# Differential attention on one core: the subtraction of the second softmax moves to GpSimd, with one more step of lag and scores over row halves

## The chip, the cores and the metric

The kernel runs on 1 core of one Trainium2 chip, as one program. The metric is device time in microseconds (us): the median over the runs of the kernel. One more execution was profiled; its trace gives the start and the duration of every instruction on TensorE (PE, with its weight loads as PEld), VectorE (DVE), ScalarE (ACT), GpSimd (POOL) and the DMA queue of SyncE (SP).

## The reference, cut to what matters

The kernel computes five blocks on 512 tokens of width 1024. The last block's mixer is a differential attention with 8 heads. Each head has two components of width 64 in its queries and keys (together 128 rows of a tile) and one value of width 128. In outline:

```
for head in 8:                      # q, k after a partial rotary embedding
    p0 = softmax(mask(q[:, 0:64]   @ k[:, 0:64].T)   * 64**-0.5)
    p1 = softmax(mask(q[:, 64:128] @ k[:, 64:128].T) * 64**-0.5)
    out = (p0 - lambda * p1) @ v          # then an RMS norm over the 128 columns
```

The kernel leaves p0 without its divisor, since the norm that follows removes a factor per row (it scales the norm's epsilon by it). It forms e0 + share * e1, where e0 and e1 are the two exponentials, share = lam * sum(e0) / sum(e1), and lam holds the negative factor.

## The kernel before, in words

Everything is float32. There is no planner: each engine has its own instruction list, written out by hand, and semaphores between them. An engine works strictly in the order of its list, so that list and the waits in it set the order of the work.

The stretch in question is `diff_attention`, which stands once in the list of TensorE, ScalarE and VectorE. It goes over 32 units `DF_UNITS` = (head, i): query tile i (128 rows) of a head against keys 0 to (i + 1) * 128, so that a head has units of width w = 128, 256, 384 and 512. In step s, TensorE makes the two score products of unit s (L1091; three banks in turn), transposes the finished probabilities of unit s - 2 with a product by the identity (L1098) and multiplies the transposed ones of unit s - 3 by the values (L1108). VectorE adds the mask, scales and takes the row minimum in one custom instruction for each component (L2262), then handles unit s - 1: the reciprocal of the second sum (L2270), the share (L2271), and the subtraction in one scalar_tensor_tensor (L2272), and copies out the product of unit s - 4 (L2277). ScalarE makes the exponentials with their sums (L1648) and copies the transposed probabilities to SBUF (L1642). Once in four units come the squares (L1576) and the sums (L993) for the norm.

The components share a tile, so before the change GpSimd makes two copies of each key tile while the input projection runs: one with rows 64 to 127 zeroed, one (`df_k`) with rows 0 to 63 zeroed (L736, L739). A score product thus runs over 128 rows of which 64 give nothing.

GpSimd's main work elsewhere is the low part of every weight slot (`low`, L638) and of the normed inputs (`input_low`, L673). In the attention itself it has nothing to do before the change. Its gated convolution in the first block (L692 to L703) runs beside an attention whose VectorE step has the form of L2262.

The probabilities live in `df_p`, three buffers in turn; a VectorE score step of unit s waits until unit s - 3 has been transposed.

Of the kernel before, what the change touches and what calls it, by code (L numbers as in the profile page):

```python
# [16 lines left out]
P = 128  # L17
# [213 lines left out]
def program(nc, xT, wstream, ada, cond, cols, kept, bigc, layerc, pos, yT, parts):  # L231
    slots_total = stream_length(parts)
    ctx = ExitStack()
    with ctx:
# [96 lines left out]
        df_k = place("df_k", [P, 8, S], F32, big + 33 * S)  # L331
        df_p = [place(f"df_p{r}", [P, 2, S], F32, big + 12288 + r * 1024) for r in range(3)]
        df_pt = [place(f"df_pt{r}", [P, S], F32, big + 12288 + 3072 + r * S) for r in range(2)]
# [19 lines left out]
        def col(name, j=0, n=1):  # L353
# [12 lines left out]
        df_min = [small[:, 2 * r:2 * r + 2] for r in range(3)]  # L366
        df_first = small[:, 18:50]
        df_second = [small[:, 6 + r:7 + r] for r in range(3)]
        df_share = [small[:, 12 + r:13 + r] for r in range(3)]
# [31 lines left out]
                 "hg_pv", "hg_out", "gate_kept", "swa_zero", "df_moved", "df_keys", "df_ms", "lam_in", "lam_exp", "stored", "act_chain", "dve_chain"]  # L401
# [62 lines left out]

        def df_keys_of(hd, c):

            return df_k[:, hd, :] if c else proj[:, 8 + hd, :]
# [167 lines left out]
        def _(pool):  # L635
# [72 lines left out]

            first_slot = 0
            for at, part in enumerate(parts):  # L710
                tiles, values = IN_PROJ[part]
                inputs = len(tiles) + len(values) + n_gates(part) + (8 if part == "first" else 0)
                if part == "first":
                    n.add(part=DT)
                    low_to(inputs + LEAD)
                    gated_convolution()
                else:
                    if part in (1, 3):
                        low_to(first_slot - 3 * DT + LEAD)
# [40 lines left out]
        def _(pe):  # L760
# [320 lines left out]
            def diff_attention():  # L1081
                a, g, items = n["att"], n["att_g"], out_norms(3)
                for step in range(len(DF_UNITS) + 3):
                    if step < len(DF_UNITS):
                        hd, i = DF_UNITS[step]
                        w = (i + 1) * P
                        for c in range(2):
                            wait(pe, sm.att_ready, a + 2 * step + c - 2 if 2 * step + c >= 3 else 0)
                            if i + c == 0:
                                pe.wait_ge(sm.df_keys, hd + 1)  # L1090
                            mm(bank[1 + (2 * step + c) % 3][:, 0:w], proj[:, hd, i * P:(i + 1) * P],  # L1091
                               df_keys_of(hd, c)[:, 0:w], start=True, stop=True).then_inc(sm.att_scores, 1)
                    if 2 <= step <= len(DF_UNITS) + 1:
                        u = step - 2
                        pe.wait_ge(sm.att_normed, u + 1)
                        wait(pe, sm.att_copied, a + u - 1 if u >= 2 else 0)
                        for t in range(DF_UNITS[u][1] + 1):
                            op = turn(bank[4 + u % 2][:, t * P:(t + 1) * P], df_p[u % 3][:, 0, t * P:(t + 1) * P], ident)  # L1098
                        op.then_inc(sm.att_turned, 1)
                    if step >= 3:  # L1100
                        u = step - 3
                        hd, i = DF_UNITS[u]
                        pe.wait_ge(sm.att_copied, a + u + 1)
                        wait(pe, sm.att_out, g + u - 1 if u >= 2 else 0)
                        if step == len(DF_UNITS) + 2:
# [5 lines left out]
                    if step >= 10 and step % 4 == 2 and step < len(DF_UNITS):  # L1111
                        group_sum(3, items, (step - 10) // 4)
                    if step == len(DF_UNITS) + 1:
# [343 lines left out]
        def _(act):  # L1457
# [176 lines left out]
            def diff_attention():  # L1634
                a, items = n["att"], out_norms(3)
                for step in range(len(DF_UNITS) + 2):
                    if step >= 2:
                        u = step - 2
# [4 lines left out]
                    if step < len(DF_UNITS):  # L1643
                        w, r = (DF_UNITS[step][1] + 1) * P, step % 3
# [5 lines left out]
                    if 8 <= step <= 28 and step % 4 == 0 or step == 32:  # L1650
                        act.wait_ge(sm.att_out, n["out"] + step - 4)
                        group_squares(3, items, step // 4 - 2)
                    if step == 31:
                        group_root(3, items, 0)
# [310 lines left out]
        def _(dve):  # L1965
# [288 lines left out]
            def diff_attention():  # L2254
                a, g, items = n["att"], n["att_g"], out_norms(3)
                for step in range(len(DF_UNITS) + 4):
                    if step < len(DF_UNITS):
                        w, r = (DF_UNITS[step][1] + 1) * P, step % 3
                        for c in range(2):
                            dve.wait_ge(sm.att_scores, a + 2 * step + c + 1)  # L2260
                            wait(dve, sm.att_turned, a + step - 2 if step >= 3 else 0)
# [11 lines left out]
                    if step >= 4:  # L2273
                        u = step - 4
# [3 lines left out]
                    if step == len(DF_UNITS) - 1:  # L2278
                        df_mean_squares(items, 0)
                    elif step == len(DF_UNITS):  # L2280
                        group_inverse(3, items, 0)
                    elif step == len(DF_UNITS) + 2:
                        group_norm(items, 0, NORM_SPREAD[3])
# [604 lines left out]
```

## Time and profile before

| | us |
|---|---|
| median of 3 runs | 3251.23 |
| fastest and slowest of them | 3250.7, 3254.67 |
| profiled execution, its own time | 3254.1 |
| span of its trace, first to last instruction | 3252.3 |
| busy in the span: TensorE, VectorE, ScalarE, GpSimd | 3187.6, 1535.7, 1225.4, 1461.1 |
| mean granted TensorE clock, 1 = full speed | 0.998 |

The busy times are sums of the durations of an engine's instructions. TensorE's matmuls are pipelined and their ends are modelled, so that neighbours overlap by a little in the trace; for TensorE the distance between starts says more than the durations. A row with an x and a number has merged that many instructions. A float32 product shows as two passes in the trace (x2), a transpose as one. Times in windows and timelines count from the start of the span.

### The profile page before, as it was taken

How to read it: one execution, taken by the hardware profiler on the slowest of the kernel's cores; microseconds unless marked ns; L12 is line 12 of the kernel's file. 1: busy time of each engine (PE TensorE's matmuls, PEld its weight loads, DVE VectorE, ACT ScalarE, POOL GpSimd, SP SyncE). 2: the span in 40 equal slices, each digit the busy share in tenths (PEclk: the TensorE clock that was granted, in tenths of full speed). 3: DMA queues.
4: the chain of work that ended last, by engine and by line, in shares of the span. 5: the costliest groups of instructions: out<-in, count | busy, mean ns of one | idle time of the engine just before them, and what ended most of it. 6: DMA issues, size and time to landing. Idle time of an engine off the chain costs nothing. (4 is left out here: it accounts for less than half of the span.)

```text
span 3252.3 us, 45243 instructions
## 1 busy us (share of the span) xinstructions
PE 3187.6 (98%) x16411; PEld 2572.6 (79%) x16411; DVE 1535.7 (47%) x2615; ACT 1225.4 (38%) x1935; POOL 1461.1 (45%) x717
## 2 busy tenths in 40 slices
PE   8999999999999999999999999999999999999998
PEld 6876788888777888788788878777888887778886
DVE  2353355501146556367655334556556354742223
ACT  3365333322345332445533243335332243553322
POOL 3540554454345445433544454446444463254442
PEclk9999999999999999999999999999999999999999
DMA  4300155532214554221555323113555322023331
GB/s 162 118 32 1 66 197 190 207 109 91 76 61 156 193 200 152 84 72 40 178 190 209 127 90 99 54 41 130 205 194 173 104 91 72 15 90 97 97 104 65
DMA packets 103117, 376.28 MB, mean 116 GB/s; under 512 B 11456, under 2 KB 11584, under 8 KB 102848
## 3 DMA queue, kind: packets, MB, share of 16 engines
q1 hardware_dynamic: 102816, 373.86, 34.1%
q8 instruction: 91, 1.49, 0.2%
q0 software_dynamic: 160, 0.52, 0.1%
q14 instruction: 50, 0.41, 0.0%
HBM read 372.24 MB, written 2.10 MB: 115 GB/s over the span
## 5 line engine op out<-in xcount | busy, mean ns | idle before, releaser
L638 POOL TENSOR_TENSOR w_lo<-raw,w_hi 128x1024 fp32r<-128x1024 f32 x494 | 1206.3, 2447 | 1372.6 <-ACT w_hi L1473 1372.4
L1473 ACT ACTIVATE w_hi<-raw 128x1024 fp32r<-128x1024 f32 x501 | 527.3, 1058 | 1174.5 <-PE bank L772 1013.9
L770 PE MATMUL bank<-h_hi,w_hi 128*128 128x512 f32 x2280 | 889.4, 390 | 0.2 <-DVE layer_const L2684 0.2
L772 PE MATMUL bank<-h_hi,w_lo 128*128 128x512 f32 x2280 | 887.1, 389 | 0.0
L771 PE MATMUL bank<-h_lo,w_hi 128*128 128x512 f32 x2280 | 887.0, 389 | 0.0
L770 PEld LDWEIGHTS bank<-h_hi,w_hi 128*128 128x128 f32 x2280 | 427.9, 188 | 91.3 <-issue 2.6
L772 PEld LDWEIGHTS bank<-h_hi,w_lo 128*128 128x128 f32 x2280 | 427.9, 188 | 89.3
L771 PEld LDWEIGHTS bank<-h_lo,w_hi 128*128 128x128 f32 x2280 | 427.9, 188 | 89.3 <-issue 1.0
L2671 DVE CUSTOM_DVE_ANT_0 ada_raw<-ada_raw,cond_row 128x1024 f32<-128x1024 f32 x192 | 317.4, 1656 | 273.6 <-DMA ada_raw<-ada 263.9
L770 PE MATMUL bank<-hid_hi,w_hi 128*128 128x512 f32 x880 | 344.0, 391 | 0.0
L772 PE MATMUL bank<-hid_hi,w_lo 128*128 128x512 f32 x880 | 342.4, 389 | 0.0
L771 PE MATMUL bank<-hid_lo,w_hi 128*128 128x512 f32 x880 | 342.4, 389 | 0.0
L2687 DVE TENSOR_TENSOR hid_lo<-layer_const,hid_hi 128x512 f32 (+1 forms) x110 | 223.5, 2032 | 108.7 <-ACT hid_hi L1853 108.7
L771 PEld LDWEIGHTS bank<-hid_lo,w_hi 128*128 128x128 f32 x880 | 165.2, 188 | 35.3 <-issue 1.0
L770 PEld LDWEIGHTS bank<-hid_hi,w_hi 128*128 128x128 f32 x880 | 165.2, 188 | 35.0 <-issue 1.0
L772 PEld LDWEIGHTS bank<-hid_hi,w_lo 128*128 128x128 f32 x880 | 165.2, 188 | 34.4
L673 POOL TENSOR_TENSOR h_lo<-proj,h_hi 128x512 fp32r<-128x512 f32 x40 | 55.6, 1405 | 302.9 <-ACT h_hi L1505 302.7
L1848 ACT ACTIVATE layer_const<-bank 128x512 f32<-128x512 f32 x110 | 65.9, 599 | 311.5 <-PE bank L772 307.3
L2110 DVE SCALAR_TENSOR_TENSOR x<-bank,mod,x 128x512 f32<-128x512 f32 x64 | 48.0, 750 | 263.9 <-PE bank L772 255.4
L2684 DVE TENSOR_TENSOR layer_const<-bank,layer_const 128x512 f32<-128x512 f32 x110 | 75.9, 690 | 200.0 <-PE bank L772 162.3
L868 PE MATMUL bank<-h_hi,w_hi 128*128 128x512 f32 x336 | 134.2, 399 | 1.5 <-ACT h_hi L1505 1.0
L869 PE MATMUL bank<-h_hi,w_lo 128*128 128x512 f32 x336 | 131.2, 391 | 0.0
(420 smaller groups left out, 3930.1 us busy)
## 6 DMA issues: line engine op xcount, KB each, us to landing
raw<-weights SPq DMA_DIRECT2D x501, 512.0 KB, 3.6
ada_raw<-ada SPq DMA_DIRECT2D x192, 512.0 KB, 4.4
layer_const<-layer_const SPq DMA_DIRECT2D x5, 512.0 KB, 3.6
x<-x_t SPq DMA_DIRECT2D x1, 2048.0 KB, 7.9
cond_row<-cond SPq DMA_DIRECT2D x4, 512.0 KB, 4.5
y_t<-x SPq DMA_DIRECT2D x8, 256.0 KB, 2.0
tables<-big_const SPq DMA_DIRECT2D x1, 768.0 KB, 7.0
cols<-columns SPq DMA_DIRECT2D x1, 569.5 KB, 8.8
```

Of the source, the lines that this page charges most:

```text
L638: nc.gpsimd.tensor_tensor(w_lo[k % RING][:, :, :], raw[k % RING][:, :, :], w_hi[k % RING][:, :, :].bitcast(F32), ALU.subtract).then_inc(sm ...
L673: nc.gpsimd.tensor_tensor(h_lo[:, c, :], tile(c), h_hi[:, c, :].bitcast(F32), ALU.subtract).then_inc(sm.part_lo, 1)
L770: mm(out, w_hi[r][:, at, :], hi, start=first and at == 0, stop=False)
L771: mm(out, w_hi[r][:, at, :], lo, start=False, stop=False)
L772: op = mm(out, w_lo[r][:, at, :], hi, start=False, stop=last and at == len(pairs) - 1)
L868: mm(out, w_hi[r][:, c, :], h_hi[:, c, :], start=c == 0, stop=False)
L869: mm(out, w_lo[r][:, c, :], h_hi[:, c, :], start=False, stop=False)
L1473: fn(w_hi[t % RING][:, :, :], raw[t % RING][:, :, :], ACT.Copy).then_inc(sm.hi_done, 1)
L1848: fn(sil[q % 2], bank[(mt + 2 * q) % 4][:, :], ACT.Silu).then_inc(sm.sil_done, 1)
L2671: v.tensor_tensor_reduce(w, w, cond_row[:, :], 1.0, 0.0, ALU.mult, ALU.add, ada_part[:, kc:kc + 1]).then_inc(sm.ada_used, 1)
L2684: v.tensor_tensor(sil[q % 2], bank[(mt + 2 * q + 1) % 4][:, :], sil[q % 2], ALU.mult).then_inc(sm.lin_free, 2)
L2687: v.tensor_tensor(hid_lo[:, q + 4 * i, :], sil[q % 2], hid_hi[:, q + 4 * i, :].bitcast(F32), ALU.subtract).then_inc(sm.part_lo, 1)
```

## The change

- GpSimd gets `diff_differences`: for every unit it waits for VectorE's reciprocal (`df_inv`), forms the share (128x1), multiplies e1 by it (width w) and adds the result to e0 (width w), with a wait on its own last instruction between the three. It stands in GpSimd's list after the weight slots up to the fourth of the output projection and before the low parts of the normed input.
- VectorE keeps the reciprocal and loses the share and the subtraction.
- The two score products take rows 0 to 63 and 64 to 127 of the same tiles, in place of 128 rows with zeroed keys. They are issued after one common wait. The key copies, `df_k` and their semaphores go.
- The transposes lag by three steps (before: two), the value products by four, the copies out by five. `df_p` gets a fourth buffer, with the columns for minima, sums and shares; `df_pt` moves to the room of `df_k`. The squares, the root and the sums of the norm shift by one step.

The diff, cut to its core:

```diff
-        df_k = place("df_k", [P, 8, S], F32, big + 33 * S)
-        df_p = [place(f"df_p{r}", [P, 2, S], F32, big + 12288 + r * 1024) for r in range(3)]
-        df_pt = [place(f"df_pt{r}", [P, S], F32, big + 12288 + 3072 + r * S) for r in range(2)]
+        df_p = [place(f"df_p{r}", [P, 2, S], F32, big + 12288 + r * 1024) for r in range(4)]
+        df_pt = [place(f"df_pt{r}", [P, S], F32, big + (33 + r) * S) for r in range(2)]
...
+            def diff_differences():
+                g = nc.gpsimd
+                for u in range(len(DF_UNITS)):
+                    w, r = (DF_UNITS[u][1] + 1) * P, u % 4
+                    p0, p1, share = df_p[r][:, 0, 0:w], df_p[r][:, 1, 0:w], df_share[r]
+                    pool.wait_ge(sm.df_inv, u + 1)
+                    g.tensor_scalar(share, share, df_first[:, u:u + 1], lam, ALU.mult, ALU.mult).then_inc(sm.df_scaled, 1)
+                    pool.wait_ge(sm.df_scaled, 2 * u + 1)
+                    g.tensor_scalar(p1, p1, share, None, ALU.mult).then_inc(sm.df_scaled, 1)
+                    pool.wait_ge(sm.df_scaled, 2 * u + 2)
+                    g.tensor_tensor(p0, p0, p1, ALU.add).then_inc(sm.att_normed, 1)
...
-                if part == 3:
-                    for hd in range(8):
-                        low_to(first_slot + 9 + 2 * hd)
-                        pool.wait_ge(sm.rope_out, len(SWA_TILES) + hd + 1)
-                        k = proj[:, 8 + hd, :]
-                        nc.gpsimd.tensor_scalar(df_k[:, hd, :], k, block64[:, HD:HD + 1], float(HD), ALU.mult,
-                                                ALU.mult).then_inc(sm.df_moved, 1)
-                        pool.wait_ge(sm.df_moved, hd + 1)
-                        nc.gpsimd.tensor_scalar(k, k, block64[:, 0:1], float(HD), ALU.mult,
-                                                ALU.mult).then_inc(sm.df_keys, 1)
...
                 low_to(first_slot + inputs + LEAD)
+                if part == 3:
+                    diff_differences()
                 input_low(lambda c: proj[:, c, :], False)
...
-                for step in range(len(DF_UNITS) + 3):
+                for step in range(len(DF_UNITS) + 4):
                     if step < len(DF_UNITS):
                         hd, i = DF_UNITS[step]
                         w = (i + 1) * P
+                        wait(pe, sm.att_ready, a + 2 * step - 1 if step else 0)
                         for c in range(2):
-                            wait(pe, sm.att_ready, a + 2 * step + c - 2 if 2 * step + c >= 3 else 0)
-                            if i + c == 0:
-                                pe.wait_ge(sm.df_keys, hd + 1)
-                            mm(bank[1 + (2 * step + c) % 3][:, 0:w], proj[:, hd, i * P:(i + 1) * P],
-                               df_keys_of(hd, c)[:, 0:w], start=True, stop=True).then_inc(sm.att_scores, 1)
-                    if 2 <= step <= len(DF_UNITS) + 1:
-                        u = step - 2
+                            rows = slice(HD * c, HD * c + HD)
+                            mm(bank[1 + (2 * step + c) % 3][:, 0:w], proj[rows, hd, i * P:(i + 1) * P],
+                               proj[rows, 8 + hd, 0:w], start=True, stop=True).then_inc(sm.att_scores, 1)
+                    if 3 <= step <= len(DF_UNITS) + 2:
+                        u = step - 3
...
-                    if step >= 3:
-                        u = step - 3
+                    if step >= 4:
+                        u = step - 4
...
                     if 1 <= step <= len(DF_UNITS):
                         u = step - 1
-                        w, r = (DF_UNITS[u][1] + 1) * P, u % 3
-                        p0, p1, share = df_p[r][:, 0, 0:w], df_p[r][:, 1, 0:w], df_share[r]
                         dve.wait_ge(sm.att_exp, a + 2 * u + 2)
-                        link(v.reciprocal(share, df_second[r]))
-                        link(v.tensor_scalar(share, share, df_first[:, u:u + 1], lam, ALU.mult, ALU.mult))
-                        v.scalar_tensor_tensor(p0, p1, share, p0, ALU.mult, ALU.add).then_inc(sm.att_normed, 1)
+                        v.reciprocal(df_share[u % 4], df_second[u % 4]).then_inc(sm.df_inv, 1)
```

## Rows read from the trace of the kernel before

**Rows 1.** One window of the attention: length, busy time (instructions), clock, DMA share, GB/s.

```profile
core 0: us, PE busy (x) PEld busy (x) DVE busy (x) ACT busy (x) POOL busy (x), PEclk, DMA share, GB/s
2756.00:2776.00 20.00, 18.11 (x112) 13.79 (x111) 16.28 (x67) 13.25 (x42) 0.00 (x0) 1.00 0.00 1
```

**Rows 2.** The chain of waits through one head: start, length, engine, tile, line.

```profile
2769.68 0.69 DVE df_p L2262
...
2770.80 0.63 DVE df_p L2272
...
2771.47 0.55 PE bank L1098 x3
...
2772.47 0.87 PE bank L1091 x4
2773.33 0.59 PE bank L1098 x4
2773.92 0.67 PE bank L1108 x6
2774.59 1.29 PE bank L1091 x4
...
2779.53 0.69 DVE df_p L2262
```

**Rows 3.** The timeline of GpSimd in the convolution: start, length, line, operation.

```profile
181.91 1.57 POOL L693 TENSOR_SCALAR proj<-proj,cols 128x512 f32<-128x512 f32 x1
183.57 1.58 POOL L695 TENSOR_SCALAR conv_tmp<-proj,cols 128x511 f32<-128x511 f32 x1
185.24 1.27 POOL L696 TENSOR_TENSOR proj<-proj,conv_tmp 128x511 f32<-128x511 f32 x1
```

**Rows 4.** GpSimd's groups by shape, whole span: busy us, mean ns of one.

```profile
L736 POOL TENSOR_SCALAR df_k<-proj,kept 128x512 f32<-128x512 f32 x8 | 5.6, 700 | 0.0
...
L703 POOL TENSOR_TENSOR dil_bias<-dil_bias,tables 128x512 f32<-128x512 f32 x4 | 5.1, 1267 | 0.3
L664 POOL TENSOR_TENSOR hg_k<-hg_k,hg_pow 128x128 f32<-128x128 f32 x8 | 3.9, 483 | 3.0 <-PE bank L1380 3.0
...
L705 POOL TENSOR_SCALAR dil_keys<-proj,kept 128x1024 f32<-128x1024 f32 x2 | 2.2, 1120 | 0.1
...
L2880 POOL MEMSET const-float32-0.0<- 128x1 f32 x1 | 0.1, 98 | 0.3 <-issue 0.3
```

**Rows 5.** TensorE's timeline where 64-row and 128-row products alternate.

```profile
249.13 0.49 PE L1225 MATMUL bank<-layer_const,kept 128*128 128x128 f32 x2
249.54 0.91 PE L1224 MATMUL bank<-proj 64*128 64x384 f32 x2
250.38 0.49 PE L1225 MATMUL bank<-layer_const,kept 128*128 128x128 f32 x2
```

**Rows 6.** TensorE's timeline at four products into groups of 32 columns.

```profile
25.04 0.43 PE L940 MATMUL bank<-sq,kept 128*32 128x128 f32 x8
25.39 0.50 PE L960 MATMUL bank<-h_hi,w_hi 128*128 128x512 f32 x1
```

**Rows 7.** Timelines in the attention: a 512-wide score, VectorE's steps on it, a reciprocal.

```profile
2767.68 0.68 PE L1091 MATMUL bank<-proj 128*128 128x512 f32 x1
...
2768.82 0.69 DVE L2262 CUSTOM_DVE_ANT_0 df_p<-bank,layer_const 128x512 f32<-128x512 f32 x1 [1.08 <-PE bank L1091]
...
2740.56 0.68 DVE L2262 CUSTOM_DVE_ANT_0 df_p<-bank,layer_const 128x512 f32<-128x512 f32 x1
...
2741.78 0.16 DVE L2270 RECIPROCAL small<-small 128x1 f32<-128x1 f32 x1
```

**Rows 8.** Timelines at both ends of the attention: GpSimd, VectorE, TensorE.

```profile
2735.99 2.36 POOL L638 TENSOR_TENSOR w_lo<-raw,w_hi 128x1024 fp32r<-128x1024 f32 x1 [3.03 <-ACT w_hi L1473]
...
2743.74 0.75 DVE L2272 SCALAR_TENSOR_TENSOR df_p<-df_p,small 128x512 f32<-128x512 f32 x1
...
2811.75 0.75 DVE L2272 SCALAR_TENSOR_TENSOR df_p<-df_p,small 128x512 f32<-128x512 f32 x1
...
2816.81 0.48 PE L868 MATMUL bank<-h_hi,w_hi 128*128 128x512 f32 x1
```

More of the change, by code:

```diff
@@ L365, in program @@
         lam_w = small[:, 151:157]
-        df_min = [small[:, 2 * r:2 * r + 2] for r in range(3)]
+        df_min = [small[:, 2 * r:2 * r + 2] for r in range(4)]
         df_first = small[:, 18:50]
-        df_second = [small[:, 6 + r:7 + r] for r in range(3)]
-        df_share = [small[:, 12 + r:13 + r] for r in range(3)]
+        df_second = [small[:, 8 + r:9 + r] for r in range(4)]
+        df_share = [small[:, 12 + r:13 + r] for r in range(4)]
         inv_rms = small[:, 80:144]
@@ L400, in program @@
                  "hg_lb", "hg_lbe", "hg_sig", "hg_ready", "hg_late", "hg_early", "hg_mm", "hg_put", "hg_wide", "hg_diag", "hg_unpacked",
-                 "hg_pv", "hg_out", "gate_kept", "swa_zero", "df_moved", "df_keys", "df_ms", "lam_in", "lam_exp", "stored", "act_chain", "dve_chain"]
+                 "hg_pv", "hg_out", "gate_kept", "swa_zero", "df_ms", "df_inv", "df_scaled", "lam_in", "lam_exp", "stored", "act_chain", "dve_chain"]
         sm = namedtuple("Semaphores", names)(*[ctx.enter_context(nc.semaphore(name)) for name in names])
@@ L463, in program @@
         DF_UNITS = [(hd, i) for hd in range(8) for i in range(TT)]
-        def df_keys_of(hd, c):
-            return df_k[:, hd, :] if c else proj[:, 8 + hd, :]
         def item(src, mat, scale, gain, out, mul=None):
@@ L1097, in diff_attention @@
                         for t in range(DF_UNITS[u][1] + 1):
-                            op = turn(bank[4 + u % 2][:, t * P:(t + 1) * P], df_p[u % 3][:, 0, t * P:(t + 1) * P], ident)
+                            op = turn(bank[4 + u % 2][:, t * P:(t + 1) * P], df_p[u % 4][:, 0, t * P:(t + 1) * P], ident)
                         op.then_inc(sm.att_turned, 1)
-                    if step >= 3:
-                        u = step - 3
+                    if step >= 4:
+                        u = step - 4
                         hd, i = DF_UNITS[u]
@@ L1104, in diff_attention @@
                         wait(pe, sm.att_out, g + u - 1 if u >= 2 else 0)
-                        if step == len(DF_UNITS) + 2:
+                        if step == len(DF_UNITS) + 3:
                             out_spread(3, items, 1)
@@ L1110, in diff_attention @@
                         op.then_inc(sm.att_pv, 1)
-                    if step >= 10 and step % 4 == 2 and step < len(DF_UNITS):
-                        group_sum(3, items, (step - 10) // 4)
-                    if step == len(DF_UNITS) + 1:
+                    if step >= 11 and step % 4 == 3 and step < len(DF_UNITS):
+                        group_sum(3, items, (step - 11) // 4)
+                    if step == len(DF_UNITS) + 2:
                         out_spread(3, items, 0)
@@ L1635, in diff_attention @@
                 a, items = n["att"], out_norms(3)
-                for step in range(len(DF_UNITS) + 2):
-                    if step >= 2:
-                        u = step - 2
+                for step in range(len(DF_UNITS) + 3):
+                    if step >= 3:
+                        u = step - 3
                         w = (DF_UNITS[u][1] + 1) * P
@@ L1643, in diff_attention @@
                     if step < len(DF_UNITS):
-                        w, r = (DF_UNITS[step][1] + 1) * P, step % 3
+                        w, r = (DF_UNITS[step][1] + 1) * P, step % 4
                         for c in range(2):
@@ L1649, in diff_attention @@
                                accum_out=df_second[r] if c else df_first[:, step:step + 1]).then_inc(sm.att_exp, 1)
[L1650 to L1653, printed above, removed]
+                    if 9 <= step <= 33 and step % 4 == 1:
+                        act.wait_ge(sm.att_out, n["out"] + step - 5)
+                        group_squares(3, items, (step - 9) // 4)
+                    if step == 32:
                         group_root(3, items, 0)
@@ L2255, in diff_attention @@
                 a, g, items = n["att"], n["att_g"], out_norms(3)
-                for step in range(len(DF_UNITS) + 4):
+                for step in range(len(DF_UNITS) + 5):
                     if step < len(DF_UNITS):
-                        w, r = (DF_UNITS[step][1] + 1) * P, step % 3
+                        w, r = (DF_UNITS[step][1] + 1) * P, step % 4
                         for c in range(2):
                             dve.wait_ge(sm.att_scores, a + 2 * step + c + 1)
-                            wait(dve, sm.att_turned, a + step - 2 if step >= 3 else 0)
+                            wait(dve, sm.att_turned, a + step - 3 if step >= 4 else 0)
                             v.tensor_tensor_reduce(df_p[r][:, c, 0:w], bank[1 + (2 * step + c) % 3][:, 0:w],
@@ L2266, in diff_attention @@
                         u = step - 1
-                        w, r = (DF_UNITS[u][1] + 1) * P, u % 3
-                        p0, p1, share = df_p[r][:, 0, 0:w], df_p[r][:, 1, 0:w], df_share[r]
                         dve.wait_ge(sm.att_exp, a + 2 * u + 2)
-                        link(v.reciprocal(share, df_second[r]))
-                        link(v.tensor_scalar(share, share, df_first[:, u:u + 1], lam, ALU.mult, ALU.mult))
-                        v.scalar_tensor_tensor(p0, p1, share, p0, ALU.mult, ALU.add).then_inc(sm.att_normed, 1)
-                    if step >= 4:
-                        u = step - 4
+                        v.reciprocal(df_share[u % 4], df_second[u % 4]).then_inc(sm.df_inv, 1)
+                    if step >= 5:
+                        u = step - 5
                         hd, i = DF_UNITS[u]
@@ L2277, in diff_attention @@
                         v.tensor_copy(proj[:, hd, i * P:(i + 1) * P], bank[6 + u % 2][:, 0:P]).then_inc(sm.att_out, 1)
-                    if step == len(DF_UNITS) - 1:
+                    if step == len(DF_UNITS):
                         df_mean_squares(items, 0)
-                    elif step == len(DF_UNITS):
+                    elif step == len(DF_UNITS) + 1:
                         group_inverse(3, items, 0)
-                    elif step == len(DF_UNITS) + 2:
+                    elif step == len(DF_UNITS) + 3:
                         group_norm(items, 0, NORM_SPREAD[3])
```

## The prediction

> **What bounds the kernel now.** I first read the page's shares: TensorE is busy nearly the whole span, so a change is worth what it moves on the chain of waits, not what an engine saves. Then a window in the stretch that the diff touches, the differential attention of the last layer [rows 1]: TensorE 18.1 of 20 us busy, VectorE 16.3, ScalarE 13.3, GpSimd nothing, the granted clock 1.00. Nobody is full, so the chain of waits comes next [rows 2]. It repeats every four units (one head, widths 128 to 512): from one VectorE score step of width 512 to the next it is 2779.53 - 2769.68 = 9.85 us. Of these, TensorE works without a break from 2771.47 to 2779.53, 8.06 us; the other 1.8 us are a detour over VectorE, where the second score step, two small operations and the 0.63 us subtraction have to end before TensorE, whose next instruction is a transpose of that result, goes on. So the stretch is TensorE's own work plus this detour.
>
> The stretch is short. The subtraction of the fourth unit ends at 2743.74 + 0.75 = 2744.5, that of the last at 2811.75 + 0.75 = 2812.5 [rows 8]: 28 units in 68.0 us. The dense projection starts at 2816.81, 4.3 us after the last subtraction, and these 4.3 us are TensorE's queue of transposes, products and sums in the same order as after the change. So I ask only when the last difference is ready.
>
> **The change, part by part.**
>
> *VectorE loses* the scaling of the share and the subtraction (the detour) and keeps the reciprocal. That alone would be worth at most 1.8 us in each of eight heads.
>
> *TensorE* lags the transposes by three steps in place of two, so a late difference no longer stops it at once. The two score products of a unit now take 64 rows each and are issued together. Do they overlap? No row of before has two row halves at work at once. The nearest one has 32-column groups: eight passes of 128 columns start at 25.04 and the next instruction at 25.39, 0.35 us [rows 6]. One after the other they would take 0.87, as the four passes of 256 columns in the chain do [rows 2]. So groups of columns overlap, and I take it that halves of rows do too. By the same row a score product of 256 columns (two passes) is 0.43 us, so a head's eight products, 2560 columns, are 4.3 us, and half of it, 2.1 us, is saved. The other bound is that nothing overlaps (a rival). The price is the change between shapes: where 64-row products alternate with 128-row ones, a 384-wide product takes 250.38 - 249.54 = 0.84 us and a 128-wide one 249.54 - 249.13 = 0.41 us [rows 5], against 1.29 / 2 = 0.65 and 0.87 / 4 = 0.22 in the chain [rows 2]: 0.2 us at each change of shape. Eight changes a head are 1.6 us. TensorE's own work in a head becomes 8.06 - 2.1 + 1.6 = 7.5 us.
>
> *GpSimd gains* three chained operations a unit: a 128x1 scaling with two factors, a single-multiply tensor_scalar over the width, an add over the width.
> - The tensor_scalar has rows of its own form (one multiply by a column, no second operation): 1.57 us at 512 [rows 3], beside the same VectorE score steps. The two-multiply form takes 0.70 at 512 and 1.12 at 1024 [rows 4], so it has a fixed part of 0.28. I take the form that the diff writes and lay that fixed part under it: 0.60, 0.92, 1.25, 1.57. Lower bound: no fixed part, 0.39, 0.79, 1.18.
> - The add: 0.48 at 128 and 1.27 at 512 [rows 4]; between them 0.75 and 1.01.
> - The small scaling has no row. Below: a 128x1 memset, 0.10; above: the 128x128 add, 0.48 [rows 4]. I take the fixed part, 0.28, since it reads and writes one element.
> - A wait for one's own last operation: 181.91 + 1.57 = 183.48 to 183.57, and 183.57 + 1.58 to 185.24 [rows 3]: 0.09, twice a unit.
>
> A unit thus takes 1.54, 2.13, 2.72 and 3.30 us on GpSimd, a head 9.69. This is over TensorE's 7.5 and about what a head took before: the work has moved to an engine that has no more room than the old loop.
>
> *The loop that it makes.* GpSimd can't take a unit before VectorE's reciprocal, which stands in VectorE's queue behind the next unit's score steps; these wait for scores that stand in TensorE's queue behind the transpose of three units back, which waits for GpSimd. It is tightest at the 384-wide unit, whose reciprocal stands behind the 512-wide scores. From the end of GpSimd's 512-wide unit: four transposes 0.59 and the product of the unit before 0.67 [rows 2], change of shape 0.2, scores until VectorE has them 2768.82 - 2767.68 = 1.14, both VectorE steps 2741.78 - 2740.56 = 1.22, the reciprocal 0.16 [rows 7] and 0.1 for its signal (an estimate, from the 0.09 of GpSimd's own waits): 4.08 us. Meanwhile GpSimd has only the 128 and 256 units, 3.67 us. So it waits 0.4 us a head, and a head is 4.08 + 2.72 + 3.30 = 10.10 us.
>
> *The sum.* GpSimd is free from its last weight step at 2735.99 + 2.36 = 2738.35 [rows 8], about when the first reciprocal is there. Four units end at 2748.0, seven more heads at 2748.0 + 70.7 = 2818.7, against 2812.5: +6.2 us. Of it 3.5 us come from the first head, which ran fast before because no queue was full yet, and 2.7 from the seven others. With the small scaling at 0.10 and the tensor_scalar without a fixed part a unit is 1.15 to 3.12, a head 3.12 + 2.47 + 4.08 = 9.67: +2.1 us. With 0.48 for the small one a head is 10.5: +9.8 us.
>
> *At nothing:* the sixteen key copies on GpSimd (0.70 us each) go; they lay in gaps between weight steps, TensorE waits for none of them. The fourth probability buffer costs space only. Squares, root and group sums move one step later with the rest; the first three are ScalarE's and VectorE's, both with room left. Behind GpSimd's new waits stand the low parts of the normed input, needed only after the last unit; the four weight slots for the projection are done before the first. If GpSimd were later still, these would start the projection late by the same time.
>
> The profiled execution took 3254.1 us for its span of 3252.3; the median of the runs is 3251.2. Plus 6.2: 3260.3 for such an execution, 3257.4 for the median; I write 3257. A measurement of this kernel can tell 0.2%, 6.5 us, from no change, so this sits at the edge.
>
> **The rivals.**
>
> *Faster: the single multiply runs like the two-multiply one.* Speaking for it: the same engine does 512 elements in 0.70 [rows 4]. Against it: both rows of the exact form say 1.57 [rows 3]. Units would be 1.32, 1.70, 2.07, 2.43, a head 2.07 + 2.43 + 4.08 = 8.58 (the chain then paces it, not GpSimd's 7.52): 2738.35 + 7.52 + 60.1 = 2805.9, -6.6 us, 3244.6. It decides between: at about 1.14 us for 512 elements the stretch comes out even. The Trainium skill (GPSIMD Engine Reference, Engine selection) holds one-input operations on this engine to be roughly line-rate. By that rule this rival would be the forecast; the trace agrees for the two-multiply form (0.70 us) and not for the single one (1.57 us).
>
> *Slower: the row halves don't overlap.* The scores then cost what they did, and TensorE has 8.06 + 1.6 = 9.7 us a head. In the loop the second score is 0.85 later and one VectorE step of 0.61 is hidden behind it: 4.32 for 4.08, a head 10.34, +7.9 us, 3259.1. For it: no row shows two row halves; against it: the column groups of [rows 6]. The Trainium skill (TensorEngine Tiling (Array Packing), Key Properties) says that tiles work independently, and that changing the mode drains the engine; the trace agrees with the second (0.2 us a change) and with the first for columns only.
>
> *Slower: the clock falls,* because TensorE is busy 7.5 of 10.1 us in place of nine tenths. The stretch is at 1.00 (the 2.4 GHz level) now [rows 1]. At 1.2 GHz transposes, product and score in the loop would take about 0.5, 0.6 and 0.8 us more: 12 us a head, 2738.35 + 9.69 + 84 = 2832, +19.5 us, 3271.
>
> **The numbers.** The likeliest case (GpSimd and its loop set the pace) has 0.59, from 3253 to 3261; its middle lies just inside 0.2%, so 0.36 of it is no change and 0.23 slower. GpSimd fast: 0.20, 0.12 faster and 0.08 no change. No overlap: 0.17, of it 0.13 slower. The clock: 0.04. Together faster 0.12, same 0.48, slower 0.40. The range goes from the fast case to a little over the dearest loop, 3244 to 3262; beyond it are the clock and the tails of the others.
>
> **What would show it.** GpSimd busy over 0.9 in this stretch, tensor_scalar at 1.57 and add at 1.27 for width 512; a head of 10.1 us; the two score products starting together; TensorE idle in front of the transposes, released by GpSimd; no subtraction on VectorE; the projection's start 6 us later against the stretch's start. I am wrong if tensor_scalar at 512 is well below 1.57, if GpSimd has idle time beyond 0.4 us a head, or if the scores start one after the other.

## The result: 0.34% slower, and the profile after

The changed kernel takes 3264.78 us (median of 6 runs, 3260.83 to 3266.34), the kernel before beside it 3253.12 (6 runs). The ratio is 1.0034, with a 95% interval of 1.0024 to 1.0044. I had forecast 3257 with a range of 3244 to 3262: the direction of the term is right, the size is not, and the time lies above the range. The base has moved too: I set out from 3251.23. The six times of the kernel before lie in two groups of three, 3250.7 to 3251.6 and 3254.7 to 3254.9, so its median falls between them, and 1.9 us of the miss are this base.

I cut the stage, from the first score product to the first product of the projection behind it, at two marks that can be read in every trace: the end of the fourth unit's difference and the end of the last one's. "Fill" is the stretch up to the first mark, "28 units" the one between them, "tail" the rest.

| profiled execution of | fill | 28 units | tail | stage | a head in the middle |
|---|---|---|---|---|---|
| before | 8.50 | 68.01 | 4.31 | 80.82 | 9.85 |
| after | 12.48 | 70.87 | 7.97 | 91.32 | 10.06 |
| difference | +3.98 | +2.86 | +3.66 | +10.50 | +0.21 |
| the prediction's terms | +3.5 | +2.7 | 0 | +6.2 | +0.25 |

The stage explains the medians (10.5 of 11.7 us, within the interval). The profiled spans differ by less, 3260.5 - 3252.3 = 8.2, because this execution reached the stage 2.7 us earlier. That need not be the change: two kernels of the experiments below (row halves alone, without and with idle products), whose lists ahead of the stage are the same, reached it at 2732.30 and 2735.69. In the later one the clock was at 0.50 for some 3.4 us near 147 us and again near 850 us; its instructions fall behind the other's by about 1.7 us at each of the two places. Here is the second place, the earlier one first; the columns are those of [rows 1]:

```profile
851.00:853.00 2.00, 2.00 (x10) 1.68 (x9) 0.28 (x1) 1.60 (x5) 0.00 (x0) 1.00 0.75 246
...
851.00:853.00 2.00, 2.00 (x5) 1.23 (x4) 0.00 (x0) 0.00 (x0) 0.43 (x1) 0.50 0.23 27
```

The kernel before's execution was at half clock near 850 us too (0.51 in the same window), the changed one's was not. So the clock ahead of the stage can add a few us to one execution and not to another. Every stage below is read from one profiled execution.

First the windows of the changed kernel, answering to [rows 1] with the same columns: the beginning, the middle, and the end of the stage, then 2 us inside the first and the last of them.

```profile
2736.00:2756.00 20.00, 15.09 (x76) 9.02 (x74) 10.09 (x51) 12.72 (x42) 17.78 (x24) 0.83 0.09 27
2756.00:2776.00 20.00, 15.63 (x108) 11.09 (x108) 9.28 (x49) 13.43 (x42) 18.09 (x25) 1.00 0.01 2
2816.00:2830.00 14.00, 13.35 (x67) 12.61 (x68) 3.75 (x9) 3.97 (x7) 4.39 (x5) 0.67 0.01 2
...
2742.00:2744.00 2.00, 1.54 (x7) 1.46 (x7) 0.93 (x6) 0.60 (x2) 1.91 (x3) 0.50 0.00 0
2816.00:2818.00 2.00, 1.35 (x7) 1.35 (x8) 0.00 (x0) 0.20 (x1) 0.60 (x1) 0.50 0.00 0
```

The middle is as forecast: GpSimd is busy 18.09 of 20 us, VectorE has gone from 16.3 to 9.3, the clock is 1.00. What was not forecast stands in the clock column (the third from the end) of the other lines: 0.83 at the start and 0.67 at the end, and 0.50 (the 1.2 GHz level) in the 2 us windows inside.

The chain of waits through one head, answering to [rows 2, 7]:

```profile
2770.26 0.35 POOL small L710
...
2770.69 1.26 POOL df_p L712
...
2772.02 0.99 POOL df_p L714
2773.01 0.34 POOL small L710
...
2773.43 1.57 POOL df_p L712
...
2775.08 1.28 POOL df_p L714
...
2776.41 0.66 PE bank L1096 x4
2777.07 0.67 PE bank L1106 x6
2777.74 1.06 PE bank L1089 x4
...
2779.53 0.60 DVE df_p L2260
...
2780.14 0.09 DVE small L2266
...
2780.32 0.35 POOL small L710
```

It is the loop of the prediction, piece by piece: GpSimd's 384-wide and 512-wide unit, then transposes, value product, scores, VectorE's score step and the reciprocal, and GpSimd again. From the 512-wide unit's end at 2776.36 to 2780.32 are 3.96 us (forecast 4.08), the two units 2.75 and 3.35 (2.72 and 3.30), the head 10.06 (10.10).

GpSimd's groups from 2736 to 2830, answering to [rows 3, 4]; the columns are those of [rows 4]:

```profile
L712 POOL TENSOR_SCALAR df_p<-df_p,small 128x512 f32<-128x512 f32 x8 | 12.5, 1565 | 0.7
L710 POOL TENSOR_SCALAR small<-small 128x1 f32<-128x1 f32 x32 | 10.8, 338 | 2.4 <-DVE small L2266 2.2
L714 POOL TENSOR_TENSOR df_p<-df_p 128x512 f32<-128x512 f32 x8 | 10.2, 1269 | 0.7
...
L712 POOL TENSOR_SCALAR df_p<-df_p,small 128x128 f32<-128x128 f32 x8 | 4.8, 604 | 0.7
```

The single multiply takes 1.57 and 0.60 us at 512 and 128, as the convolution's rows said; the small scaling takes 0.34 against the 0.28 that I took. GpSimd waits for the reciprocal 2.2 us in all.

TensorE's timeline at the row halves, where [rows 5, 6] were all that could be asked:

```profile
2777.67 1.13 PE L1089 MATMUL bank<-proj 64*128 64x512 f32 x4
2778.73 0.33 PE L1096 MATMUL bank<-kept,df_p 128*128 128x128 f32 x1
```

Both 512-wide products together take 2778.73 - 2777.67 = 1.06 us. One of them takes 0.86 over 128 rows (two 512-wide scores of the kernel before start at 2739.01 and 2739.87), so two would take 1.72: the halves run side by side, at 0.86 + 0.2.

Both ends of the stage, answering to [rows 8]: GpSimd first, then TensorE, with the two waits of a head in the middle.

```profile
2733.36 2.35 POOL L633 TENSOR_TENSOR w_lo<-raw,w_hi 128x1024 fp32r<-128x1024 f32 x1 [3.04 <-ACT w_hi L1471]
2735.80 0.34 POOL L710 TENSOR_SCALAR small<-small 128x1 f32<-128x1 f32 x1
...
2744.47 1.26 POOL L714 TENSOR_TENSOR df_p<-df_p 128x512 f32<-128x512 f32 x1
...
2815.34 1.26 POOL L714 TENSOR_TENSOR df_p<-df_p 128x512 f32<-128x512 f32 x1
```

```profile
2733.25 0.49 PE L1089 MATMUL bank<-proj 64*128 64x128 f32 x4 [1.06 <-DVE small L2748]
...
2773.07 0.55 PE L1096 MATMUL bank<-kept,df_p 128*128 128x128 f32 x3 [0.75 <-POOL df_p L714]
...
2776.41 0.66 PE L1096 MATMUL bank<-kept,df_p 128*128 128x128 f32 x4 [1.50 <-POOL df_p L714]
...
2813.32 0.55 PE L1096 MATMUL bank<-kept,df_p 128*128 128x128 f32 x3 [1.90 <-POOL df_p L714]
...
2816.65 1.12 PE L1096 MATMUL bank<-kept,df_p 128*128 128x128 f32 x4 [2.34 <-POOL df_p L714]
2817.56 1.49 PE L1106 MATMUL bank<-df_pt,df_v 128*128 128x128 f32 x6
...
2822.15 1.91 PE L1106 MATMUL bank<-df_pt,df_v 128*128 128x128 f32 x8
...
2824.57 0.78 PE L867 MATMUL bank<-h_hi,w_hi 128*128 128x512 f32 x1
```

Read the same forms against each other. Four transposes take 1.12 us here and 0.66 in the middle of the stage, eight value passes 1.91, where the kernel before takes 1.06 in the same place:

```profile
2810.89 0.55 PE L1098 MATMUL bank<-kept,df_p 128*128 128x128 f32 x3 [1.39 <-DVE df_p L2272]
...
2812.56 0.66 PE L1098 MATMUL bank<-kept,df_p 128*128 128x128 f32 x4 [0.68 <-DVE df_p L2272]
...
2815.56 1.06 PE L1108 MATMUL bank<-df_pt,df_v 128*128 128x128 f32 x8
```

The clock there, in the kernel before:

```profile
2814.00:2816.00 2.00, 2.00 (x21) 2.00 (x19) 1.04 (x2) 0.66 (x2) 0.03 (x1) 1.00 0.00 0
```

So the tail has the same instructions in the same order, at half speed, behind waits of 1.90 and 2.34 us in place of 1.39 and 0.68.

### The profile page after: what moved, and what is told of

The parts are those of the page before. It is cut to its first block and busy times, and to the rows that moved or that the text cites. A ratio compares the mean times of both kernels' runs of the same rounds, so it can differ in the third digit from the quotient of the medians.

```text
span 3260.5 us, 45286 instructions
## 1 busy us (share of the span) xinstructions
PE 3183.2 (98%) x16411; PEld 2568.2 (79%) x16411; DVE 1506.3 (46%) x2551; ACT 1224.3 (38%) x1935; POOL 1524.0 (47%) x797
```

## The experiments

My theory after the two traces: the middle is GpSimd's pace as forecast, and what the forecast lacks is TensorE's clock in the tail. Rivals: the tail is long because of waiting, whatever the clock; the half clock at the start is what made the fill long; the row halves, by giving TensorE less to do, are what lost the clock. All ratios are to runs of the kernel before on the same chip, whose medians were 3251.5 to 3251.9.

**A second multiply in GpSimd's scaling.** The multiply by 1.0 changes no value.

```diff
-                    g.tensor_scalar(p1, p1, share, None, ALU.mult).then_inc(sm.df_scaled, 1)
+                    g.tensor_scalar(p1, p1, share, 1.0, ALU.mult, ALU.mult).then_inc(sm.df_scaled, 1)
```

> The changed kernel with one edit: GpSimd's wide scaling gets a second multiply by 1.0, so that it has the two-multiply form. Theory (GpSimd's chain sets the pace of the attention): the scaling at width 512 falls from 1.57 to about 0.70 us, a head from 10.06 to about 8.7 us, the first head gets 1.9 us shorter; together about 11 us less than the changed kernel, and 3 us more if TensorE's clock then stays up: about 3250 to 3254. Rival (TensorE's order and the added step of lag set the pace): GpSimd waits more, a head stays at 10.06 and the time at 3264.

3250.96 us, ratio 0.9996 (0.9987 to 1.0005). GpSimd's groups in that run:

```profile
L712 POOL TENSOR_SCALAR df_p<-df_p,small 128x512 f32<-128x512 f32 x8 | 5.6, 695 | 0.7
...
L712 POOL TENSOR_SCALAR df_p<-df_p,small 128x128 f32<-128x128 f32 x7 | 2.6, 374 | 0.7
```

The same elements take 0.70 us with two multiplies and 1.57 with one, and a head falls to 8.54 us, as the fast rival has it (8.58). But the stage is 80.58, only 0.24 shorter than before: fill 12.20, 28 units 60.42, tail 7.96, with the clock at 0.5 in both ends. Of a gain of 7.6 us in the 28 units, 7.4 went to the ends. TensorE's first 512-wide scores, then its tail and the clock there:

```profile
2736.29 2.08 PE L1089 MATMUL bank<-proj 64*128 64x512 f32 x4 [0.65 <-DVE small L2260]
...
2802.46 0.55 PE L1096 MATMUL bank<-kept,df_p 128*128 128x128 f32 x3 [1.24 <-POOL df_p L714]
...
2806.00:2808.00 2.00, 2.00 (x12) 2.00 (x11) 0.29 (x1) 0.60 (x1) 0.00 (x0) 0.50 0.00 0
```

**Idle products in the waits of the end.** Work that gives nothing, added to the changed kernel with the helper `idle_products`, which the kernel before already uses in other stretches: 256 columns ahead of the scores of the second to fifth unit, and two and three products of 384 ahead of the transposes of the last two.

```diff
+                        if 1 <= step <= 4:
+                            idle_products(7, 1, 256)
...
+                        if u >= 30:
+                            pe.wait_ge(sm.att_ready, a + 64)
+                            idle_products(1, u - 28)
                         pe.wait_ge(sm.att_normed, u + 1)
```

> The changed kernel with TensorE kept busy in its waits at both ends of the attention: one idle product of 256 columns ahead of the scores of steps 1 to 4, and two and three of 384 columns ahead of the last two transposes. Nothing else is changed. Theory (the half clock at both ends is the part that the prediction left out): the granted clock stays at 1.00 there, the stretch from the last difference to the projection's first product goes back from 8.0 to about 4.4 us, the start gains up to 0.7: 3.5 to 4.5 us less, about 3260.5. Rival (the late start of the projection is due to the order of the queue): the clock rises or not, the 8.0 us stay and the time is 3264 or more.

3258.16 us, ratio 1.0016 (1.0007 to 1.0025). TensorE at the end:

```profile
2815.67 2.10 PE L916 MATMUL bank<-kept 128*128 128x384 f32 x6
2818.17 0.66 PE L1101 MATMUL bank<-kept,df_p 128*128 128x128 f32 x4 [0.40 <-POOL df_p L714]
...
2821.05 1.06 PE L1111 MATMUL bank<-df_pt,df_v 128*128 128x128 f32 x8
```

Four transposes are back at 0.66 and eight value passes at 1.06: the tail is 4.19 us, though TensorE still waits for GpSimd. That settles the first rival: it is the clock. At the start the half clock only came later (from 2743.0 to 2749.9), and the second head took 11.94 us; the next run adds more products there.

**Idle products at both ends.** As above, with products also ahead of the transposes of the first units.

```diff
+                        elif 1 <= u <= 7:
+                            pe.wait_ge(sm.att_ready, a + 2 * step)
+                            idle_products(1 + (2 * step + 2) % 3, (1, 2, 2, 0, 0, 2, 2)[u - 1], 256 if u == 1 else 384)
```

> The changed kernel with idle products in the waits of the first two heads as well as in those of the last two units, so that the clock stays at 1.00 throughout. If the pace of the first four units is GpSimd's and the clock costs next to nothing there: fill about 12 us, second head 10.1 in place of 10.5, tail 4.2, stage about 86.5 us, 3256 us, so still some 4 us above the kernel before, what the prediction had without the tail. If the half clock is what made the first head long: fill about 9 us, 3253 us.

3258.47 us, ratio 1.0020 (1.0011 to 1.0029). A window at its start and one at its end, to be read against those of the changed kernel:

```profile
2742.00:2744.00 2.00, 2.00 (x13) 1.20 (x12) 0.43 (x1) 1.47 (x5) 1.86 (x2) 1.00 0.00 0
...
2816.00:2818.00 2.00, 2.00 (x21) 2.00 (x20) 1.04 (x2) 0.65 (x2) 0.00 (x0) 1.00 0.00 0
```

With the clock at 1.00 throughout, the fill is 12.73, no shorter than at half clock (12.48), the second head 10.04 (10.50), the 28 units 70.33, the tail 4.19. The second rival falls: the fill is GpSimd's. The stage is 87.25, +6.4 us against before, where the prediction's sum was +6.2. So the sum was right for a TensorE at full clock, in part by luck (the fill is 0.7 us above its term, the 28 units 0.4 below theirs), and the rest is the clock: 3.7 us in the tail and 0.5 in the second head.

**Full rows again.** The changed kernel with scores over 128 rows and the key copies of before (of the edit, the scores):

```diff
                         for c in range(2):
-                            rows = slice(HD * c, HD * c + HD)
-                            mm(bank[1 + (2 * step + c) % 3][:, 0:w], proj[rows, hd, i * P:(i + 1) * P],
-                               proj[rows, 8 + hd, 0:w], start=True, stop=True).then_inc(sm.att_scores, 1)
+                            mm(bank[1 + (2 * step + c) % 3][:, 0:w], proj[:, hd, i * P:(i + 1) * P],
+                               (df_k[:, hd, 0:w] if c else proj[:, 8 + hd, 0:w]), start=True,
+                               stop=True).then_inc(sm.att_scores, 1)
```

> The changed kernel with the scores over all 128 rows and the zeroed key copies again; GpSimd's subtraction and the third step of lag stay. It asks whether the half clock at the end comes from the waits on GpSimd or from TensorE having less to do since the halves. If from the waits on GpSimd (the last units of 2.7 and 3.3 us leave TensorE idle with either kind of scores), the tail stays near 8 us at a clock of 0.5 and a head becomes about 10.3 us (the second score 0.85 us later, one VectorE step of 0.6 behind it): stage about 92 us, 3265 us, as the changed kernel. If from the halves, the clock stays at 1.00 and the tail is back at 4.3 us: stage about 88 us, 3261 us. If GpSimd itself were not the pace, a head would fall to about 9.7 us.

3262.41 us, ratio 1.0027 (1.0016 to 1.0038). Windows at the start and the end:

```profile
2742.00:2744.00 2.00, 2.00 (x11) 1.40 (x11) 0.33 (x1) 1.42 (x5) 1.83 (x2) 1.00 0.00 0
...
2814.00:2816.00 2.00, 0.00 (x0) 0.00 (x0) 0.09 (x1) 0.32 (x1) 1.92 (x2) 0.50 0.00 0
2816.00:2818.00 2.00, 1.95 (x9) 1.95 (x10) 0.00 (x0) 0.60 (x1) 0.00 (x0) 0.50 0.03 8
```

Fill 12.66, a head 10.10, tail 7.88, stage 91.27: the same as with halves. Here TensorE kept its clock at the start, and the fill is no shorter for it. In the tail TensorE stands still in a whole window (0.00 of 2 us) while GpSimd works (1.92), and the clock falls to 0.5. So the third rival falls for the tail: the clock is lost there behind the waits on GpSimd, with either kind of scores. For the start it stands: there the clock fell with the halves and not with full rows. And under GpSimd's pace the halves are worth 0.04 us a head.

**Row halves alone**, in the kernel before (no key copies, subtraction on VectorE, lag of two steps). Of the edit, the scores:

```diff
-                            if i + c == 0:
-                                pe.wait_ge(sm.df_keys, hd + 1)
-                            mm(bank[1 + (2 * step + c) % 3][:, 0:w], proj[:, hd, i * P:(i + 1) * P],
-                               df_keys_of(hd, c)[:, 0:w], start=True, stop=True).then_inc(sm.att_scores, 1)
+                            rows = slice(HD * c, HD * c + HD)
+                            mm(bank[1 + (2 * step + c) % 3][:, 0:w], proj[rows, hd, i * P:(i + 1) * P],
+                               proj[rows, 8 + hd, 0:w], start=True, stop=True).then_inc(sm.att_scores, 1)
```

> The kernel before with one part of the change alone: scores over 64 rows in the row halves, no key copies; the subtraction stays on VectorE, the lag at two steps. If the halves overlap and each change of shape costs 0.2 us, TensorE's own work in a head falls by 0.5 us, from 9.85 to 9.3 us a head: 4 us less than before, 3249. If they did not overlap, a head would be 1.6 us longer: 13 us more, 3266.

3250.96 us, ratio 0.9994 (0.9985 to 1.0003). A head is 9.39, the 28 units 64.87 (-3.1), but the tail 7.43 (+3.1). TensorE near its end, and the clock there:

```profile
2804.04 0.55 PE L1087 MATMUL bank<-kept,df_p 128*128 128x128 f32 x3 [1.84 <-DVE df_p L2261]
...
2805.72 0.66 PE L1087 MATMUL bank<-kept,df_p 128*128 128x128 f32 x4 [0.68 <-DVE df_p L2261]
2806.21 1.15 PE L1097 MATMUL bank<-df_pt,df_v 128*128 128x128 f32 x5
...
2808.00:2810.00 2.00, 2.00 (x12) 2.00 (x11) 0.75 (x1) 0.63 (x1) 0.04 (x1) 0.50 0.00 0
```

The wait of 1.39 us in the kernel before is 1.84 here, since the scores ahead of it end sooner, and the clock falls at 2806.3: in this execution (3250.41 us) the gain in the loop comes back as a tail at half clock. Whether every execution pays it isn't shown: three of the eleven took 3247.3 to 3248.0, as short as the shortest with the waits filled (3247.4, below).

**Halves alone, with idle products in the last waits.** Two kernels; the second has one product fewer at each place (two and one in place of three and two) and is the one shown.

```diff
+                        if u >= 30:
+                            pe.wait_ge(sm.att_ready, a + 64)
+                            idle_products(1, 32 - u)
                         pe.wait_ge(sm.att_normed, u + 1)
```

> The kernel before with row halves alone, and idle products in the waits of the last two units. Halves alone gained 3.1 us in 28 units and gave 3.1 back in a tail at half clock. If that is the clock: tail 7.4 to about 4.3 us, stage 77.7 us, 3248 us, 0.999 of before. If the tail is long for another reason (the transposes late behind VectorE), it stays at 7.4 us and the time at 3251 us.

> Row halves alone with fewer idle products than the run of that kind before: two of 384 columns ahead of the transposes of the last but one unit, one ahead of those of the last. In that run the clock stayed at 1.00, but the products themselves ended some 1.2 us after the data were there (tail 5.5 us). If the tail at 7.4 us is the clock, it is now 4.2 to 4.4 us, stage about 77.7 us, 3248 us. If shorter idle work doesn't hold the clock, the tail is 7 us or more and the time 3251 us.

The first: 3251.19 us, ratio 0.9992 (0.9983 to 1.0001), tail 5.52 at clock 1.00; by its own time it says nothing, since the idle products ended after the data were there and ate a part of the gain. The second: 3250.14 us, ratio 0.9985 (0.9976 to 0.9994), tail 4.24, stage 77.60, 3.2 us less than before and less than halves alone. The medians of halves alone and of this one differ by only 0.8 us. Its profiled execution took 3250.54 us in spite of the shorter stage: it is the one that lost some 3.4 us to half clock ahead of the stage, which that of halves alone did not.

**Fast scaling with the last waits filled**: the edits of the first two runs above, at the end of the stage only.

> The changed kernel with a second multiply by 1.0 in the wide GpSimd scaling and idle products in the waits of the last two units. If the tail at half clock is a cost by itself, it goes from 8.0 to 4.2 us and the rest stays: stage about 76.8 us, 3247 us, 0.9985 of before. If the time lost in the tail were only moved (waiting for GpSimd anyhow), the stage stays at 80.6 us, 3251 us.

3246.76 us, ratio 0.9983 (0.9974 to 0.9992): tail 4.42 in place of 7.96, stage 77.04.

**VectorE keeps the subtraction; lag and halves stay.** GpSimd's `diff_differences` is not called.

```diff
-                        v.reciprocal(df_share[u % 4], df_second[u % 4]).then_inc(sm.df_inv, 1)
+                        w, r = (DF_UNITS[u][1] + 1) * P, u % 4
+                        p0, p1, share = df_p[r][:, 0, 0:w], df_p[r][:, 1, 0:w], df_share[r]
+                        link(v.reciprocal(share, df_second[r]))
+                        link(v.tensor_scalar(share, share, df_first[:, u:u + 1], lam, ALU.mult, ALU.mult))
+                        v.scalar_tensor_tensor(p0, p1, share, p0, ALU.mult, ALU.add).then_inc(sm.att_normed, 1)
```

> The changed kernel with one part undone: the share and the subtraction are on VectorE again, with one step more of lag, four buffers and the row halves kept. Theory (the move to GpSimd costs, the lag and the halves gain): VectorE's own work, about 8.3 us a head, sets the pace, a head is 8.4 to 8.8 us; with a longer drain the stretch is some 8 us shorter than before: about 3245, 20 us less than the changed kernel. Rival (the lag itself costs, whoever subtracts): 3255 or more.

3244.01 us, ratio 0.9977 (0.9968 to 0.9986), a head of 8.36, stage 71.46. Then **the lag alone** (with the fourth buffer and the common wait that belong to it), the same with the 128-row scores and key copies.

> The third step of lag alone: subtraction on VectorE, scores over all 128 rows with the key copies, as in the kernel before. Row halves alone gave 0.46 us a head, halves and lag together 1.5 (a head of 8.36). If the lag is what takes the detour over VectorE away, a head is TensorE's own work in it, which the full-row kernel with GpSimd's subtraction shows as 8.9 us busy of 10.1: about 9.0 us, stage about 76 us, 3247 us. If the halves are needed for that (TensorE full at 8.9 to 9.8 with either lag), a head stays near 9.8 us and the time at 3251 us.

3246.15 us, ratio 0.9980 (0.9971 to 0.9989), a head of 9.00, stage 75.80. The windows of the two, with lag and halves first:

```profile
2760.00:2790.00 30.00, 29.35 (x200) 20.49 (x198) 28.18 (x115) 24.02 (x74) 0.00 (x0) 1.00 0.01 2
```

```profile
2760.00:2790.00 30.00, 29.33 (x180) 22.68 (x179) 26.96 (x110) 22.31 (x71) 0.00 (x0) 1.00 0.01 2
```

TensorE is busy 29.3 of 30 us in both: one more step of lag removes the detour over VectorE without taking anything from VectorE, and then the halves take 9.00 - 8.36 = 0.64 us off a head. With the halves VectorE, at 28.18 of 30 us, is nearly full as well, so which of the two sets that pace isn't shown. The eleven times of the version with both lie in two groups, five at 3241.5 to 3242.1 and five at 3247.1 to 3248.6, with the median between them, so the medians show less than the 4.3 us between the two stages. The mean granted clock of each execution parts the groups too (0.998 in the shorter five, 0.995 or 0.996 in the longer); the profiled execution is of the shorter five, so where the clock fell in the others stays open. Both versions beat the kernel before and the changed one.

## Why the prediction was wrong, step by step

- **What failed: the tail.** I wrote that the 4.3 us behind the last subtraction "are TensorE's queue of transposes, products and sums in the same order as after the change", and carried them over at nothing. The order is the same; the speed is not. The term should have been +3.7 us: TensorE stands still ahead of the tail, waiting for GpSimd's last two differences (1.90 and 2.34 us), and the tail then runs at a clock of 0.50, 7.97 us in place of 4.31. Shown by the two runs that filled the waits at that place in the changed kernel (4.19 us each) and by the two of halves alone, without and with idle products (7.43, 4.24).
- **The clock rival was cut wrong.** It stood as all or nothing: the whole stage at 1.2 GHz, +19.5 us, 0.04. The stage kept 1.00 wherever the loop runs, with waits of 0.75 and 1.50 us in each head, and lost it at both ends. The Trainium skill (TensorE: Matmul & The Clock Gate, HAM oscillation) tells of waits on transfers between groups of products, after which each group starts at the half rate again. The trace agrees in the tail (0.50, from within the wait of 2.34 us behind that of 1.90) and not in the loop (1.00).
- **What parts the waits stays open.** Not the length of a single one: a wait of 1.84 us in the halves-alone run was followed by half clock, and so was one of 1.24 in the tail of the fast scaling, while 1.50 in each head was not. Nor does the same start always lose the clock: the changed kernel and the fast scaling issue the same first scores behind the same waits (1.06, about 0.35, 0.52 us), and the clock fell 6.7 us into the stage in one and 2.5 in the other; with lag, halves and the subtraction on VectorE, again behind these waits, it stayed at 1.00.
- **The fill: right, 0.4 us short** (+3.5 forecast, +3.98 measured). GpSimd began 2735.80 - 2733.25 = 2.55 us behind the first score (2.36 by [rows 8]), and four units took 9.93 for 9.69, of which 0.24 are the small scaling at 0.34.
- **The loop: right.** A head is 10.06 (forecast 10.10). The 28 units are +2.86, of which 0.44 are the second head at half clock.
- **The single multiply: right.** 1.57 us was the right row to take; by the rule of the Trainium skill (GPSIMD Engine Reference, Engine selection) weighed in the prediction it would have been the 0.70 of the other form.
- **The detour: too large, without effect on the sum.** I read 8.06 us of TensorE's own work and 1.8 of detour from the chain. But TensorE is busy 18.11 of 20 us in [rows 1], 8.9 of a head's 9.85, so it works during a part of the detour; with the lag alone a head is 9.00. The detour is worth 0.85 us a head. With halves and lag a head is 8.36 and TensorE busy nearly throughout, where I had 7.5 for its work. GpSimd's pace lay above both.
- **The key copies: right at nothing.** The two versions with full rows and the third step of lag, which have them, reach the stage at 2732.61 and 2732.70; without them the changed kernel and its variants reach it at 2732.25 to 2733.25.
- **The halves: right that they overlap** (1.06 us for two 512-wide products), and their net is right in size: 2.1 saved less 1.6 for changes of shape is 0.5 a head, against 0.64 between the two lag versions. The rival without overlap priced a head at 10.34; full rows gave 10.10; the 0.2 for a change of shape, which it counted in the loop, is not there without 64-row products.
- **The fast rival was wrong by the same step.** It gave -6.6 us; with the scaling at 0.70 the loop came as priced (8.54 for 8.58) and the stage was only 0.24 shorter. 3.5 of the missing us are the tail, shown by filling its waits (7.96 to 4.42). The fill of 12.20, where 9.9 was priced, ran at half clock too: the first two 512-wide scores took 2.01 us, start to start, for 1.06, and GpSimd waited 0.74 and 1.27 us for reciprocals behind such scores. That the clock is the whole cause is argued; no run filled the waits there.
- **What the change is made of.** Lag and halves with the subtraction left on VectorE: 71.46. With it on GpSimd: 91.32. Moving the subtraction alone costs 19.9 us of stage, of which 15.8 are left when idle products hold the clock (87.25); 9.4 were there to be had from the other two parts.

## What to carry to other kernels

Ask of every wait that a change moves or lengthens what TensorE does right behind it: a tail of unchanged instructions is not an unchanged tail if the engine has stood still ahead of it. A detour over a busy engine can be taken off the path with one more step of lag; moving the work to a slower engine makes that engine the pace, and the lag can't hide a pace. And a gain inside a loop is only a gain when the clock behind the loop is looked at as well: row halves alone gained 3.1 us and, in the profiled execution, paid them back in the last 7.

## What the runs showed of the hardware that I had not expected

- On GpSimd a tensor_scalar with one multiply is slower than one with two: 1.57 against 0.70 us at 128x512, 0.60 against 0.37 at 128x128, same operands, one kernel apart by that alone.
- Work that gives nothing, put into waits of TensorE, made a stage shorter: 3.5 us in the fast-scaling version (80.58 to 77.04; the medians 3250.96 and 3246.76), 3.2 in halves alone (80.79 to 77.60; the medians 3250.96 and 3250.14).
- The same change of scores, from 128 rows to row halves, is worth 0.04, 0.46 or 0.64 us a head, by what stands in its way: GpSimd's pace, the detour over VectorE, or neither.
